# One decoder layer on eight cores: output stores of 128 rows, and the last weight chunk loaded in two halves

## The chip, the cores and the metric

The kernel runs on 8 cores of one Trainium2 chip as one launch. The metric is the device time of the slowest core in microseconds (us). Eight cores work on 64 tokens each and read the same weights; they do not speak to each other. All times below are in us unless marked otherwise.

## What is computed

The reference is one layer of a hybrid decoder over 512 tokens of width 1024, in float32:

```python
x = x + 0.5 * swiglu(rms_norm(x, g1), wg1, wu1, wd1)          # 1024 -> 2816 -> 1024
z = rms_norm(x, g_mix) @ w_in                                 # 1024 -> 512 pool | 512 q | 128 k | 128 v
x = x + concat[rms_norm(pool(z)), rms_norm(attention(z))] @ w_out
x = x + 0.5 * swiglu(rms_norm(x, g2), wg2, wu2, wd2)
gate = sigmoid(rms_norm(x, g_ple) @ w_ple_gate)               # 1024 x 1024
x = x + gate * (p @ w_ple_proj)                               # the output, 512 x 1024
```

`pool` is a causal mean over windows of 2, 4, 8 and 16 tokens less the token itself, with one 128x128 map per group. `attention` has 8 heads over 2 key heads, a window of 128 tokens, normalised q and k and a learned sink per head. The change concerns the last two lines alone.

## The kernel before

Each core holds its 64 tokens and, for the attention window, the 128 before them. The weights, 160 chunks of 128 x 1024 floats (512 KB) each, are streamed from HBM by SyncE (SP) into a ring of slots in SBUF, most of them two chunks to a DMA, the last ones singly. The table `LOADS` (lines 86 to 112) lists for each DMA its chunk, how many chunks it takes and after how many used chunks (`w_used`) its slot is free. `load` (L353 to L361) waits for that count, and issues the DMA with a semaphore of its slot. SP executes its instructions in order, so after the last load come the stores of the output, each behind its wait.

In the last stage, the tokens lie in `x_nat` as 128 rows of 512 floats: row q holds the left half (columns 0 to 511) of token q, and row 64 + q its right half. The output in HBM is `out`, 64 rows of 1024 floats. The gate product (lines 1123 to 1139) takes the last 8 chunks, 152 to 159, in two parts of four. In each part the first two chunks (n = 0, 1) hold the weights of columns 0 to 255 of each half, two k tiles to a chunk. The chunk n = 2 holds four k tiles of columns 256 to 383, and n = 3 four k tiles of columns 384 to 511. PE waits for a chunk once (`raw_ready`, L1127), and then does its 8 matmuls, 4 k tiles times 2 halves, each of which stands as two records in the profile. So the last chunk, 159, completes the third piece of the gate.

`PIECES` (L351) are the three column ranges 0 to 255, 256 to 383 and 384 to 511. For each, ScalarE takes the sigmoid (L572), once w_used reaches 158, 159 and 160, VectorE multiplies with the projection (L803) and adds to `x_nat` (L804), which raises `out_ready`. SP waits for `out_ready` and issues two stores, one for rows 0 to 63 and one for rows 64 to 127 (L370 to L374), so there are six: two of 64 rows x 1 KB and four of 64 rows x 512 B. At its end SP waits until all six have landed (L375, shown as L139 in the profile).

Of the kernel before, what the change touches and what calls it, by code (L numbers as in the profile page):

```python
# [24 lines left out]
P = 128  # L25
# [16 lines left out]
COLS = 512  # L42

CHUNK = 1024
# [37 lines left out]
CHUNKS = C_PLE + KD  # L82
# [3 lines left out]
def slot_plan():  # L86

    done = {x: C_DOWN1 + i + 1 for i, x in enumerate(DOWN_ORDER)}
    pair_bytes = 2 * 2 * TOK * 4
    free = [(0, i, 2) for i in range(0, RAW_SLOTS, 2)]  # L90
    for e in range(ACT_SLOTS):
        last_pair = ((e + 1) * CHUNK * 4 - 1) // pair_bytes
        free.append((max(done[half, j] for half in range(2) for j in range(last_pair + 1)), RAW_SLOTS + e, 1))
    free += [(C_MIX, RAW_SLOTS + ACT_SLOTS + e, 1) for e in range(HI_LATE)]
    slot, signal, turn, loads, count = [], [], [], [], [0] * (RAW_SLOTS + ACT_SLOTS + HI_LATE)
    while len(slot) < CHUNKS:
        c = len(slot)
        when, i, n = best = min(free)
        free.remove(best)
        singly = n == 2 and (c < SINGLES or c >= CHUNKS - SINGLES_LATE)  # L100
        for k in range(n if singly else 1):
            count[i + k] += 1
            width = 1 if singly else n
            loads.append((c + k, width, when))
            slot += [i + k + j for j in range(width)]
            signal += [i + k] * width
            turn += [count[i + k]] * width
        free.append((c + n, i, n))
    return slot, signal, turn, loads


SLOT, SIGNAL, SLOT_TURN, LOADS = slot_plan()
# [24 lines left out]
def layer(nc, weights, x_in, consts_in, out):  # L137
    es = ExitStack()
    with es:  # L139
# [3 lines left out]
        def sem(name):  # L143
            return es.enter_context(nc.semaphore(name))
# [13 lines left out]
        def at(name, shape, offset, dt=F32):  # L158
            return nc.alloc_sbuf_tensor_at(name, shape, dt, offset=offset)
# [18 lines left out]
        raw, lo = [], []  # L178
# [21 lines left out]
        s = at("s", [P, QP, TOK], h_at + 6144)  # L200
# [26 lines left out]
        x_nat = at("x_nat", [P, COLS], h_at)  # L227
# [18 lines left out]
        row_sq = stat[:, 44:48]  # L246

        raw_loaded = [sem(f"raw_loaded{i}") for i in range(len(ring))]
        x_loaded = [sem(f"x_loaded{i}") for i in range(2)]
        consts_loaded = sem("consts_loaded")  # L250
        memsets, mask_rounded = sem("memsets"), sem("mask_rounded")
# [34 lines left out]
        ple_gate, out_ready, out_stored = sem("ple_gate"), sem("out_ready"), sem("out_stored")  # L286
# [13 lines left out]
        def raw_ready(c):  # L300

            return raw_loaded[SIGNAL[c]], 16 * SLOT_TURN[c]
# [16 lines left out]
        def unit_first(u):  # L319
            return C_GU2 + 2 * KD * u  # L320

        def unit_done(u, j):

            if u == 2:
                return C_LAST + (j + 1) * (C_DOWN2 - C_LAST) // 2
            return unit_first(u) + max(i for i, (jj, _) in enumerate(unit_uses(u)) if jj == j) + 1

        def side_rows(side):
            return slice(side * OWN, (side + 1) * OWN)
# [21 lines left out]
        PIECES = (slice(0, GROUP), slice(GROUP, GROUP + P), slice(GROUP + P, COLS))  # L351

        @block.sync  # L353
        def _(sp):
            def load(c, n, when):

                if when:
                    sp.wait_ge(w_used, when)
                src = weights[c * P * CHUNK:(c + n) * P * CHUNK].rearrange("(p n) -> p n", p=P)
                dst = twice[SLOT[c] // 2][:] if n == 2 else raw[SLOT[c]]  # L360
                sp.dma_start(dst, src).then_inc(raw_loaded[SIGNAL[c]], 16)  # L361

            middle = TABLE_ROOM + HALF * TOK
            sp.dma_start(table_x[:, 0:middle], x_in[:, 0:middle]).then_inc(x_loaded[0], 16)
            sp.dma_start(table_x[:, middle:], x_in[:, middle:]).then_inc(x_loaded[1], 16)
            for c, n, when in LOADS:
                if c == RAW_SLOTS:
                    sp.dma_start(consts[:], consts_in).then_inc(consts_loaded, 16)
                load(c, n, when)
            for n, cols in enumerate(PIECES):  # L370
                sp.wait_ge(out_ready, n + 1)
                for side in range(2):
                    sp.dma_start(out[:, side * COLS + cols.start:side * COLS + cols.stop],
                                 x_nat[side_rows(side), cols]).then_inc(out_stored, 16)  # L374
            sp.wait_ge(out_stored, 2 * 16 * len(PIECES))  # L375

        @block.gpsimd
        def _(pool):
# [429 lines left out]
        def _(pe):  # L808
# [60 lines left out]
            for n, (half, j) in enumerate(DOWN_ORDER):  # L869
                c = C_DOWN1 + n  # L870
# [17 lines left out]
            def tile(dst, x, c, col, n, first, last):  # L888

                return nc.tensor.matmul(dst, x, raw[SLOT[c]][:, col:col + n], start=first, stop=last)  # L890

            def both(dst, x, c, col, n, first, last):

                for side in range(2):
                    ins = tile(dst[side_rows(side), 0:n], x, c, col + side * n, n, first, last)
                return ins
# [39 lines left out]
            for k in range(KD):  # L936
                c = (C_KV0, C_KV1)[k // HALF]
# [72 lines left out]
            for pair in range(2):  # L1010
                cols = slice(pair * P, (pair + 1) * P)
# [21 lines left out]
            for k in range(G):  # L1033
                c = C_WP + k
# [7 lines left out]
            def turn_x(g, ready, turned):  # L1042

                pe.wait_ge(ready, g + 1)
                for j in range(2):
                    ins = turn(bank[X_BANKS[g]][:, j * P:(j + 1) * P], x_nat[:, (2 * g + j) * P:(2 * g + j + 1) * P])
                ins.then_inc(turned, 1)

            for g in range(2):
                for n in range(2):  # L1050
                    c = C_WA + 2 * g + n
# [7 lines left out]
            def fold_squares(n):  # L1059

                pe.wait_ge(xs_paired, n + 1)
                nc.tensor.matmul(bank[FOLD_BANKS[n]][:, 0:1], fold, row_sq[:, 2 * n:2 * n + 1], start=True, stop=True)\
                    .then_inc(xs_summed, 1)
# [19 lines left out]
            for u in range(3):  # L1083
# [3 lines left out]
                for i, (j, k) in enumerate(unit_uses(u)):  # L1087
# [5 lines left out]
                    c = unit_first(u) + i  # L1093
# [13 lines left out]
            for g in range(2):  # L1107
                for n in range(NF // 2):
                    c = C_DOWN2 + g * (NF // 2) + n
# [13 lines left out]
            for part, ks in enumerate(K_GROUPS):  # L1123
                pe.wait_ge(h3_ready, part + 1)
                for n in range(4):
                    c = C_PLE + HALF * part + n
                    pe.wait_ge(*raw_ready(c))  # L1127
                    if n < 2:
                        for j in range(2):
                            k = ks[2 * n + j]  # L1130
                            ins = both(bank[PLE_BANKS[0]], h2_f[:, k, :], c, j * COLS, GROUP, k == 0, k == KD - 1)
                    else:
                        for j, k in enumerate(ks):
                            ins = both(bank[PLE_BANKS[n - 1]], h2_f[:, k, :], c, j * GROUP, P, k == 0, k == KD - 1)
                    ins.then_inc(w_used, 1)
                    if part == 0 and n == 1:
                        turn_x(1, x3_ready, x3_turned)
                    if part == 0 and n == 3:
                        fold_squares(1)
# [116 lines left out]
```

## Time and profile before

| | |
|---|---|
| time, median of 3 runs | 271.65 (271.36 to 271.97) |
| the profiled execution: its time | 270.69 |
| its span, slowest core (core 6) | 268.9 |
| spans of cores 0 to 7 | 267.3, 267.3, 267.6, 267.5, 267.9, 268.7, 268.9, 268.8 |
| PE busy | 258.8 (96% of the span) |
| VectorE, ScalarE busy | 151.3 (56%), 127.5 (47%) |
| DMA, queue of SP | 85.56 MB, 95.1% of 16 engines' span |
| granted TensorE clock, cores 0 to 7 | 0.995 to 0.999 |

The span runs from the first to the last instruction of a core; the execution's own time is 1.8 longer. Times within the span are counted from its start. "SPq" is SP's queue of instructions: a duration there is the time to issue a DMA, not to move its data. The share of the DMA engines is a mean over 16 of them, so one busy engine shows as about 0.06.

### The profile page before, as it was taken

The numbers are of one execution on the slowest core, as the hardware profiler recorded it, in microseconds if no ns is written. First come the engines' busy times: TensorE is split into PE (matmuls) and PEld (weight loads), VectorE is DVE, ScalarE is ACT, GpSimd is POOL, SyncE is SP. The second block draws the span as 40 slices with busy tenths as digits, with TensorE's granted clock in tenths as the row PEclk, the third lists the DMA queues.
The fourth block names the chain that finished last, engine by engine and source line by source line (L and its number), as shares of the span: only waits on it lengthen the run. The fifth ranks groups of instructions, "written<-read, shape, count | busy, mean of one in ns | idle before, by whom it ended". The sixth has DMA issues, their size and how long they took to land.

```text
span 268.8 us, 4531 instructions; the slowest of 8 cores (267.3 to 268.9 us)
## 1 busy us (share of the span) xinstructions
PE 258.8 (96%) x1853; PEld 213.2 (79%) x1853; DVE 151.3 (56%) x253; ACT 127.5 (47%) x226; POOL 2.9 (1%) x11
## 2 busy tenths in 40 slices
PE   8699999999999999999999999999999999999983
PEld 8699999999999999999999995676533336666652
DVE  2698998998888888885555256985300101001003
ACT  4887776876767676784444145453203010300031
POOL 0000000000000000000000020000000000000000
PEclk9999999999999999999999999999999999999999
DMA  6999999999999999999999999999999999999931
GB/s 168 312 318 340 340 349 333 329 338 339 343 335 346 317 321 360 332 345 341 344 327 348 341 332 335 324 341 329 334 343 343 331 347 337 336 332 329 338 137 44
DMA packets 14900, 85.85 MB, mean 319 GB/s; under 512 B 1696, under 2 KB 2080, under 8 KB 6816
## 3 DMA queue, kind: packets, MB, share of 16 engines
q1 hardware_dynamic: 14880, 85.56, 95.1%
q8 instruction: 15, 0.25, 0.4%
q14 instruction: 5, 0.04, 0.0%
HBM read 85.29 MB, written 0.26 MB: 318 GB/s over the span
## 4 chain that ended last, share of the span: by engine, by line
PE 77%; DMA 10%; DVE 9%; ACT 1%; issue 1%; SPq 0%; DVEq 0%
PE bank L822 35%; PE bank L890 22%; PE bank L824 16%; DMA twice<-in_weights 10%; DVE lo L594 3%; PE bank L829 1%; DVE window L669 1%; PE bank L976 1%; PE bank L1002 1%; DVE window L678 1%; ACT hi L407 0%; DVE stat L715 0%; DVE gate_up L620 0%; DVE gate_up L625 0%; PE bank L1021 0%
## 5 line engine op out<-in xcount | busy, mean ns | idle before, releaser
L822 PE MATMUL bank<-h,hi 128*128 128x384 f32 x352 | 98.5, 359 | 2.6 <-ACT hi L423 2.3
L594 DVE TENSOR_TENSOR lo<-twice,hi 128x1024 fp32r<-128x1024 f32 x66 | 80.3, 1223 | 15.9 <-ACT hi L407 15.5
L824 PE MATMUL bank<-h,lo 128*128 128x192 f32 x352 | 85.2, 252 | 0.0
L407 ACT ACTIVATE hi<-twice 128x1024 fp32r<-128x1024 f32 x65 | 68.0, 1052 | 17.3 <-PE bank L824 15.8
L822 PEld LDWEIGHTS bank<-h,hi 128*128 128x128 f32 x352 | 65.7, 188 | 3.3 <-ACT hi L423 2.5
L824 PEld LDWEIGHTS bank<-h,lo 128*128 128x128 f32 x352 | 65.7, 191 | 0.0
L822 PE MATMUL bank<-act,hi 128*128 128x384 f32 x176 | 50.1, 359 | 0.0
L890 PE MATMUL bank<-twice,h_f 128*64 128x512 f32 (+4 forms) x292 | 49.0, 450 | 1.0 <-DMA twice<-in_weights 0.6
L824 PE MATMUL bank<-act,lo 128*128 128x192 f32 x176 | 44.1, 250 | 0.0
L890 PEld LDWEIGHTS bank<-twice,h_f 128*64 128x64 f32 (+1 forms) x292 | 22.4, 140 | 22.2 <-issue 18.3
L824 PEld LDWEIGHTS bank<-act,lo 128*128 128x128 f32 x176 | 33.6, 191 | 0.0
L822 PEld LDWEIGHTS bank<-act,hi 128*128 128x128 f32 x176 | 33.1, 188 | 0.0
L791 DVE SCALAR_TENSOR_TENSOR act_nat<-bank,stat,gate_s 128x512 f32<-128x512 f32 (+1 forms) x3 | 2.1, 707 | 33.7 <-PE bank L890 33.7
L436 ACT ACTIVATE part_lo<-bank 128x384 f32<-128x384 f32 x22 | 10.7, 484 | 12.4 <-PE bank L824 12.4
L890 PE MATMUL bank<-twice,act 128*64 128x256 f32 x128 | 15.1, 381 | 0.0
L620 DVE TENSOR_TENSOR gate_up<-bank,part_lo 128x384 f32<-128x384 f32 x22 | 12.2, 555 | 5.1 <-ACT part_lo L436 4.9
L625 DVE TENSOR_TENSOR gate_up<-gate_up,rstd 128x384 f32<-128x384 f32 x22 | 12.3, 558 | 3.5 <-DVE gate_up L620 0.6
L443 ACT ACTIVATE silu<-gate_up 128x192 f32<-128x192 f32 x22 | 8.0, 364 | 11.1 <-DVE gate_up L625 11.1
L890 PEld LDWEIGHTS bank<-twice,act 128*64 128x64 f32 x128 | 9.0, 137 | 4.9 <-issue 0.7
L890 PE MATMUL bank<-raw,h_f 128*64 128x512 f32 (+2 forms) x60 | 12.3, 509 | 0.0
L560 ACT ACTIVATE gate_s<-bank,stat 128x512 f32<-128x512 f32 (+1 forms) x3 | 2.0, 651 | 21.2 <-PE bank L890 21.2
L532 ACT ACTIVATE x_sq<-x_nat 128x256 f32<-128x256 f32 x4 | 1.7, 417 | 19.3 <-DVE x_nat L754 19.3
(150 smaller groups left out, 178.3 us busy)
## 6 DMA issues: line engine op xcount, KB each, us to landing
twice<-in_weights SPq DMA_DIRECT2D x63, 1024.0 KB, 26.6
raw<-in_weights SPq DMA_DIRECT2D x20, 512.0 KB, 20.0
twice<-in_weights SPq DMA_DIRECT2D x14, 512.0 KB, 14.4
consts<-in_consts SPq DMA_DIRECT2D x1, 576.0 KB, 34.2
table_x<-in_x SPq DMA_DIRECT2D x1, 412.0 KB, 3.3
table_x<-in_x SPq DMA_DIRECT2D x1, 384.0 KB, 5.5
out<-x_nat SPq DMA_DIRECT2D x2, 64.0 KB, 2.2
out<-x_nat SPq DMA_DIRECT2D x4, 32.0 KB, 1.9
```

Of the source, the lines that this page charges most:

```text
L407: nc.scalar.activation(hi_slot(c)[:], raw[SLOT[c]], ACT.Copy).then_inc(w_hi_act, 1)
L436: nc.scalar.activation(part_lo[:], psum[:, 2 * b:2 * b + 2, TOK:2 * TOK], ACT.Copy).then_inc(gu_copied, 1)
L443: nc.scalar.activation(silu[:], gate_up[:, 0, :], ACT.Silu).then_inc(silu_done, 1)
L594: nc.vector.tensor_tensor(lo[SLOT[c]][:], raw[SLOT[c]], f32(hi_slot(c)[:]), ALU.subtract)\
L620: link(nc.vector.tensor_tensor(gate_up[:], psum[:, 2 * b:2 * b + 2, 0:TOK], part_lo[:], ALU.add))
L625: nc.vector.tensor_tensor(gate_up[:], gate_up[:], rstd1[:].unsqueeze(1).broadcast_to([P, 2, TOK]), ALU.mult).then_inc(gu_scaled, 1)
L669: link(nc.vector.tensor_tensor(window[g][:], last[:, :, length - widths[g]:length], last[:, :, length - widths[g] - back:length - back], A ...
L678: nc.vector.scalar_tensor_tensor(own, own, 1.0 / POOL_WINDOWS[g], near_x[:, :, NEAR:NEAR + OWN], ALU.mult, ALU.subtract).then_inc(window_r ...
L822: ins = nc.tensor.matmul(dst[:, 0:2 * TOK], w[0], x.rearrange("p a t -> p (a t)"), start=first, stop=False)
L824: ins = nc.tensor.matmul(dst[:, 0:TOK], w[1], x[:, 0, :], start=False, stop=last)
L829: return nc.tensor.transpose(dst, src, ident[rows, rows])
L890: return nc.tensor.matmul(dst, x, raw[SLOT[c]][:, col:col + n], start=first, stop=last)
```

## The change

Two edits. First, each of the three pieces is stored by one DMA. `out` is seen as (side, token, column), 2 x 64 x columns, and all 128 rows of `x_nat` go there at once. Second, chunk 159 is loaded by two DMAs of 128 rows x 512 floats, with a semaphore each: the first half holds k tiles 0 and 1 of its four, the second half 2 and 3. PE waits for the first half ahead of the first matmul, and for the second ahead of the third k tile (j = 2).

```diff
+        last_half = sem("last_half")
@@ load
                 if when:
                     sp.wait_ge(w_used, when)
+                if c == CHUNKS - 1:
+                    row = weights[c * P * CHUNK:(c + 1) * P * CHUNK].rearrange("(p n) -> p n", p=P)
+                    sp.dma_start(raw[SLOT[c]][:, 0:COLS], row[:, 0:COLS]).then_inc(last_half, 16)
+                    sp.dma_start(raw[SLOT[c]][:, COLS:], row[:, COLS:]).then_inc(raw_loaded[SIGNAL[c]], 16)
+                    return
@@ the stores
             for n, cols in enumerate(PIECES):
                 sp.wait_ge(out_ready, n + 1)
-                for side in range(2):
-                    sp.dma_start(out[:, side * COLS + cols.start:side * COLS + cols.stop],
-                                 x_nat[side_rows(side), cols]).then_inc(out_stored, 16)
-            sp.wait_ge(out_stored, 2 * 16 * len(PIECES))
+                sp.dma_start(out.rearrange("q (s n) -> s q n", s=2)[:, :, cols], x_nat[:, cols]).then_inc(out_stored, 16)
+            sp.wait_ge(out_stored, 16 * len(PIECES))
@@ the gate product on PE
-                    pe.wait_ge(*raw_ready(c))
+                    pe.wait_ge(*((last_half, 16) if c == CHUNKS - 1 else raw_ready(c)))
 ...
                         for j, k in enumerate(ks):
+                            if c == CHUNKS - 1 and j == 2:
+                                pe.wait_ge(*raw_ready(c))
                             ins = both(bank[PLE_BANKS[n - 1]], h2_f[:, k, :], c, j * GROUP, P, k == 0, k == KD - 1)
```

The end of SP's instructions before. The names are the target and the source of each DMA, the numbers the shape of the target in elements; `twice_55` is the slot pair of chunks 158 and 159.

```order
L361 DMA twice_70<-in_weights 128x1024 [waits w_used] x2
L361 DMA twice_54<-in_weights 128x1024 [waits w_used] x2
L361 DMA twice_55<-in_weights 128x1024 [waits w_used] x2
L373 DMA out<-x_nat 64x256 [waits out_ready]
L373 DMA out<-x_nat 64x256
L373 DMA out<-x_nat 64x128 [waits out_ready]
L373 DMA out<-x_nat 64x128
L373 DMA out<-x_nat 64x128 [waits out_ready]
L373 DMA out<-x_nat 64x128
L139 UNCONDITIONAL_BRANCH [waits out_stored]
```

The same place of SP's instructions after the change:

```order
L367 DMA twice_70<-in_weights 128x1024 [waits w_used] x2
L367 DMA twice_54<-in_weights 128x1024 [waits w_used] x2
L367 DMA twice_55<-in_weights 128x1024 [waits w_used]
L362 DMA twice_55<-in_weights 128x512 [waits w_used]
L363 DMA twice_55<-in_weights 128x512
L378 DMA out<-x_nat 2x64x256 [waits out_ready]
L378 DMA out<-x_nat 2x64x128 [waits out_ready] x2
L139 UNCONDITIONAL_BRANCH [waits out_stored]
```

One load has become two, and six stores three, each with a wait of its own and a target of three levels. No instruction moves on PE, ScalarE or VectorE; PE has one wait more, inside the last chunk.

## Rows read from the trace of the kernel before

**Rows 1.** The page's DMA packets and DMA issues: count, KB each, us to landing

```profile
DMA packets 14900, 85.85 MB, mean 319 GB/s; under 512 B 1696, under 2 KB 2080, under 8 KB 6816
...
twice<-in_weights SPq DMA_DIRECT2D x63, 1024.0 KB, 26.6
raw<-in_weights SPq DMA_DIRECT2D x20, 512.0 KB, 20.0
twice<-in_weights SPq DMA_DIRECT2D x14, 512.0 KB, 14.4
consts<-in_consts SPq DMA_DIRECT2D x1, 576.0 KB, 34.2
table_x<-in_x SPq DMA_DIRECT2D x1, 412.0 KB, 3.3
table_x<-in_x SPq DMA_DIRECT2D x1, 384.0 KB, 5.5
out<-x_nat SPq DMA_DIRECT2D x2, 64.0 KB, 2.2
out<-x_nat SPq DMA_DIRECT2D x4, 32.0 KB, 1.9
```

**Rows 2.** The chain that ended last, core 6: start, duration, what

```profile
245.35 17.80 DMA twice<-in_weights
...
263.19 1.12 PE bank L890 x16
...
264.33 0.38 ACT open_s L572
...
264.73 0.30 DVE open_s L803
...
265.05 0.29 DVE x_nat L804
```

**Rows 3.** Timeline of SP's queue (start, duration): core 6, its last store alone, core 0

```profile
263.26 3.93 SPq L373 DMA_DIRECT2D out<-x_nat  x6
...
266.60 0.60 SPq L373 DMA_DIRECT2D out<-x_nat  x1
...
261.88 3.73 SPq L373 DMA_DIRECT2D out<-x_nat  x6
```

**Rows 4.** Waits of SP's queue from 245 on, core 6: total, times, longest

```profile
SPq L373 <- DVE x_nat L804: 16.4, 1, 16.4
...
SPq L139 <- DMA out<-x_nat: 1.3, 1, 1.3
```

**Rows 5.** Span and granted clock of core 0

```profile
core 0: 267.3 us, clock 0.995
```

**Rows 6.** Windows of core 6: length, five engines' busy time (count), clock, DMA share, GB/s

```profile
261.00:262.00 1.00, 0.84 (x10) 0.32 (x6) 0.00 (x0) 0.57 (x2) 0.00 (x0) 1.00 0.08 33
...
264.00:264.50 0.50, 0.28 (x6) 0.04 (x2) 0.11 (x1) 0.17 (x1) 0.00 (x0) 1.00 0.07 16
264.50:265.00 0.50, 0.00 (x0) 0.00 (x0) 0.27 (x1) 0.19 (x1) 0.00 (x0) 1.00 0.48 115
...
264.00:265.80 1.80, 0.28 (x6) 0.04 (x2) 0.70 (x3) 0.37 (x1) 0.00 (x0) 1.00 0.30 73
265.80:268.40 2.60, 0.00 (x0) 0.00 (x0) 0.00 (x0) 0.00 (x0) 0.00 (x0) 1.00 0.21 51
...
268.10:268.40 0.30, 0.00 (x0) 0.00 (x0) 0.00 (x0) 0.00 (x0) 0.00 (x0) 1.00 0.01 2
```

**Rows 7.** Timeline of VectorE at the end, core 6, piece 1

```profile
262.35 0.43 DVE L803 TENSOR_TENSOR open_s<-proj,open_s 128x256 f32<-128x256 f32 x1 [5.05 <-ACT open_s L572]
262.81 0.42 DVE L804 TENSOR_TENSOR x_nat<-x_nat,open_s 128x256 f32<-128x256 f32 x1
```

**Rows 8.** Timeline of PE at the end: core 6's last two chunks, and one of 16 matmuls

```profile
261.95 2.32 PE L890 MATMUL bank<-twice,h_f 128*64 128x128 f32 x32 [0.16 <-DMA twice<-in_weights]
...
258.17 1.09 PE L890 MATMUL bank<-twice,h_f 128*64 128x128 f32 x16 [0.37 <-DMA twice<-in_weights]
```

## The prediction

> **What bounds the kernel now.** First the page's DMA lines [rows 1]: 106 DMAs (63+20+14+1+1+1+2+4), nearly all weights, and a packet count under 512 B of 1696, which is 106 x 16: every DMA of this kernel so far reports its end from 16 DMA engines. Then the chain that ended last on the slowest core, core 6 [rows 2]: the reader is to see that the last weights land at 263.19, that 1.12 of matmuls, one sigmoid and two VectorE operations follow, and that the last piece of the output is ready at 265.34. Then the SyncE queue [rows 3]: the six stores are issued back to back from 263.26, about 0.6 each, the sixth only at 266.60, though its data was ready at 265.34: the queue is 1.26 late. A store lands 1.9 after its issue [rows 1]; the sequencer's own wait agrees (266.60 + 0.60 + 1.3 = 268.5 [rows 3, 4]), and the span ends 0.4 later, at 268.9. On core 0 the same six are issued from 261.88 [rows 3], so it ends earlier (267.3 [rows 5]); its last store waits for the queue too. All times are of one profiled execution, which took 270.69 with a span of 268.9. The median of the runs shown is 271.65; I add my differences to that.
>
> **Part 1, the stores: what goes.** Three of six issues of 0.6. If nothing else changed, the third store would be issued as soon as its data is ready, at 265.34 instead of 266.60: 1.26 less on core 6.
>
> **Part 1, what comes.** A new kind of transfer. The order shows its target as 2 x 64 x 256 (or 128) elements where the old ones were 64 x 256: the two halves of a row of `x_nat` stand 2 KB apart in a row of `out`, so the target's outermost count is 2. Every DMA of the profile has 64 or 128 as outermost count on both sides, and ran on 16 engines. No row shows one with 2. Its cost is therefore bounded from both sides. If a DMA is cut into equal shares along the outermost count of both sides, 128 against 2 leaves two shares: 64 packets on each of two engines, where the old store gave four packets to each of 16. If it is cut by rows, all 16 work and the store is as cheap as before. I take two engines: the shape that the instruction carries is the one thing that differs from all 106 DMAs of rows 1.
>
> The Trainium skill, "DMA: Bandwidth & Descriptors", section "Why a DMA increments its semaphore by 16 and not by 1", states this as a rule: the number of engines is the largest up to 16 that divides the outermost counts of both sides. By it this is 2. No run here has shown it, and the 16 completions of each DMA in rows 1 fit it without proving it.
>
> What two engines cost. Prices for one packet come from windows of core 6 [rows 6], as DMA share x 16 engines x length, divided by the packets in it. The two first stores (128 packets of 1 KB) fall in 264.00 to 265.80: 0.30 x 16 x 1.80 / 128 = 0.068. The other four (256 packets of 512 B) in 265.80 to 268.40: 0.21 x 16 x 2.60 / 256 = 0.034. That is with 16 engines drawing on 64 rows at once, at 15 GB/s for each busy engine. A nearly lone engine, in 261.00 to 262.00, moved 33 GB/s at a share of 0.08, which is 26 GB/s: 0.040 for 1 KB and 0.020 for 512 B. Each of the two engines now gets 64 packets of 1 KB and then 64 + 64 of 512 B:
> - lone-engine pace: 64 x 0.040 + 128 x 0.020 = 5.1
> - pace of the old stores: 64 x 0.068 + 128 x 0.034 = 8.7
>
> I take 6.4, on the side of the lone engine: two are nearer to one than to sixteen, and the row of the lone engine is of 4 and 8 KB packets, so small ones should run somewhat below its rate.
>
> Where it starts and ends. Piece 1 is ready at 263.23 [rows 7] and its store is issued at 263.26, as before. Its data began to move 1.2 later: the share is 0.07 in 264.00 to 264.50 and 0.48 in the next half microsecond [rows 6]. Data of the last old store was out by 268.10 (share 0.01 from there [rows 6]), 0.4 ahead of its landing. So: 263.26 + 1.2 + 6.4 + 0.4 + 0.4 = 271.7, which is 2.8 more than 268.9. Stores 2 and 3 are issued at about 264.2 and 265.3, so their packets are in line at 265.4 and 266.5, before those ahead of them (264.5 + 2.6 at least, 267.1, for store 1 alone) are done: the two engines never run dry, and when pieces 2 and 3 are ready no longer counts. The break-even is 3.6 of engine time in the place of 6.4: then 263.26 + 1.2 + 3.6 + 0.8 gives the old 268.9.
>
> **Part 2, the last chunk in halves.** What it can give: on core 6 PE does the last two chunks' 32 matmuls in 2.32 [rows 8], of which twice 1.09 is work, so it waits 0.14 for the last landing. With the first half there sooner, PE would go on at once: 0.14 earlier for piece 3, and nothing for pieces 1 and 2. On core 0, whose weights are early, nothing. What it costs: one more issue of about 0.6 on SyncE at 246, ahead of the stores; SyncE then waits 16.4 for piece 1 [rows 4], so that is hidden, and even 16 us late it would be in time. One more wait on PE, with the 8 last matmuls behind it and the last sigmoid behind those: at most the 0.14 back. In my forecast the gain of 0.14 is hidden, since the end is set by the two engines' line: zero.
>
> **Sum:** +2.8 on core 6. Core 5 and 7 are within 0.1 of it in issue times. Core 0 issues its first store 1.4 earlier and stays 1.4 ahead. 271.65 + 2.8 = 274.5. With the ends 5.1 and 8.7: +1.5 and +5.1, 273.2 and 276.8.
>
> **Rivals.**
> - *Two engines at the pace of the old stores.* What speaks for it: all store packets seen took 0.068 and 0.034, and they went to HBM as the new ones do, while the 26 GB/s is a load. Against: they were 16 engines at once. Then 8.7 in the place of 6.4: 276.8.
> - *The stores spread over 16 engines after all, and the change is faster.* Place: SyncE's queue behind piece 3. The third store is issued at 265.34 less the 0.14 of part 2, at 265.2; 1.9 and 0.4 later is 267.5, so -1.4: 270.3. For it: every DMA of the profile ran on 16, the source side still has 128 rows, and the sequencer's time is what the last store waited for. Against: the 2 in the target's shape. It decides if the three stores take less than 3.6 of an engine's time in all; with all 16 engines they take 0.8 (6.4 / 8). The same page of the Trainium skill speaks for it in its "Rules for kernel authors": two transfers to disjoint halves of the partitions should be one of 128; by that alone it would be this case.
> - *16 engines, but the new form costs as much to issue or land as two old ones* (1.2 for an issue, so about 0.6 late, and a landing of 2.2, as the 64 KB stores [rows 1], or more): -0.5 to +0.3, 271.6. Nothing in the rows speaks for it beyond that.
>
> **How the numbers follow.** A measurement of this kernel can tell about 0.2% (0.54) from no change. Two engines, forecast: 0.62, 274.5, own range 273.2 to 276. Two engines at the old pace: 0.20, 276.8. Sixteen engines and a gain: 0.14, 270.3. Sixteen without a gain: 0.04, 271.6. Both cases of two engines are slower by more than 0.2%, and a quarter of the last one is too: slower 0.83, the rest of the last one 0.03, faster 0.14. The range leaves out the two cases of sixteen (0.18) and takes both paces of two with a little at each end: 272.9 to 277.6.
>
> **What would show it.** Step "two engines": from 264.5 on core 6 the DMA share is flat at 2/16, about 0.12, for 5 to 9 us, and the packets under 512 B are 104 DMAs x 16 less 3 x 14 = 1622; with 16 engines they are 1664 and the share has short peaks as now. Step "price": the share's plateau ends at 270.9 (269.6 at the lone pace, 273.2 at the old one), and it moves 40 GB/s at 6.4. Step "issue": three stores at 263.3, 264.2 and 265.3, and the first wait for their end over 4 us. Step "halves": PE's gap before the last matmuls goes, 0.14, and the output's third piece is ready near 265.2, with no effect on the end. The forecast is wrong if the stores land 2 us after issue, and wrong in its size if the plateau ends outside 269.6 to 273.2.

## The result, and the profile after

The changed kernel took 274.91 (median of 3 runs, 273.18 to 275.38) against 271.69 before; by ratio it is 1.0116 of before, 95% interval 1.0076 to 1.0156, so 3.2 slower (2.1 to 4.2). A fourth run, with the cores of one die at a granted clock near 0.82, took 315.41 and is left out of median and ratio. The profiled execution took 274.91, span 273.1.

The page of the changed kernel answers rows 1 first. The store rows have no third number, since the profile found no landing of 16 engines for them:

```profile
DMA packets 14954, 85.85 MB, mean 314 GB/s; under 512 B 1622, under 2 KB 2006, under 8 KB 6870
...
out<-x_nat SPq DMA_DIRECT2D x1, 128.0 KB
out<-x_nat SPq DMA_DIRECT2D x2, 64.0 KB
```

There are 104 DMAs. With 16 completions each there would be 1664 packets under 512 B; there are 42 fewer, 14 for each store. So each store reports its end from two engines. By the rule of the Trainium skill ("DMA: Bandwidth & Descriptors", section "Why a DMA increments its semaphore by 16 and not by 1") this is what 2 x 64 rows should get, and the trace agrees.

The windows of core 0 answer rows 6. Columns are the window and its length, busy time of PE, weight load, VectorE, ScalarE and GpSimd with counts, then clock, DMA share and GB/s:

```profile
263.00:264.00 1.00, 0.00 (x0) 0.00 (x0) 0.16 (x1) 0.00 (x0) 0.00 (x0) 1.00 0.13 32
264.00:265.00 1.00, 0.00 (x0) 0.00 (x0) 0.00 (x0) 0.00 (x0) 0.00 (x0) 1.00 0.12 26
265.00:266.00 1.00, 0.00 (x0) 0.00 (x0) 0.00 (x0) 0.00 (x0) 0.00 (x0) 0.52 0.13 47
...
267.00:268.00 1.00, 0.00 (x0) 0.00 (x0) 0.00 (x0) 0.00 (x0) 0.00 (x0) 0.50 0.14 44
268.00:269.00 1.00, 0.00 (x0) 0.00 (x0) 0.00 (x0) 0.00 (x0) 0.00 (x0) 0.50 0.14 43
269.00:269.80 0.80, 0.00 (x0) 0.00 (x0) 0.00 (x0) 0.00 (x0) 0.00 (x0) 0.50 0.11 33
```

The share is flat at 0.12 to 0.14, which is two of 16 engines, and lasts from 263.0 to about 269.6: 6.6.

The timeline of SP's queue (core 0, core 4) and the wait for the stores at the end (core 4) answer rows 3 and 4:

```profile
261.81 1.87 SPq L378 DMA_DIRECT2D out<-x_nat  x3
...
264.58 1.87 SPq L378 DMA_DIRECT2D out<-x_nat  x3
```

```profile
SPq L139 <- DMA out<-x_nat: 6.3, 1, 6.3
```

```profile
core 0: 270.3 us, clock 0.990
...
core 4: 273.1 us, clock 0.994
...
core 6: 271.0 us, clock 0.993
```

SP is done with its three issues in 1.9 and then waits 6.3 where it waited 1.3. The reader should take one measure from these rows: the span less the issue of the first store. It is 270.3 - 261.81 = 8.5 on core 0 and 273.1 - 264.58 = 8.5 on core 4, and 8.49 to 8.58 on all eight cores. Before, it was 5.36 to 5.64 (core 0 by rows 3 and 5: 5.4). So from the first store's issue to the end it now takes 2.9 to 3.2 longer, core by core.

The spans themselves are a worse guide. Before, core 6 was last; now it is core 4, and its first store comes 2.8 after core 0's. Two operations of ScalarE, on core 0 and then on core 4, show where this arose:

```profile
50.18 0.36 ACT L447 ACTIVATE silu<-gate_up 128x192 f32<-128x192 f32 x1 [0.95 <-DVE gate_up L629]
...
155.91 0.46 ACT L457 ACTIVATE h_f<-table_x 128x192 f32<-128x192 f32 x1 [7.06 <-DVE table_x L647]
```

```profile
50.28 0.37 ACT L447 ACTIVATE silu<-gate_up 128x192 f32<-128x192 f32 x1 [0.69 <-DVE gate_up L629]
...
158.56 0.46 ACT L457 ACTIVATE h_f<-table_x 128x192 f32<-128x192 f32 x1 [7.21 <-DVE table_x L647]
```

Core 4 was 0.1 behind at 50 and 2.65 behind at 156. In between PE never waited on either core, but the same matmul took longer on core 4. From 50 to 155, core 0 and then core 4 (count, total, mean ns of one, idle time):

```profile
L826 PE MATMUL bank<-h,hi 128*128 128x384 f32 x216 | 61.5, 359 | 0.0
```

```profile
L826 PE MATMUL bank<-h,hi 128*128 128x384 f32 x218 | 63.3, 364 | 0.0
```

Why it took longer stays open; the mean granted clock of core 4 is not the lower one (0.994 against 0.990). It is not the change: the lateness is there long before the stores, and one to three cores that end 2 to 3 later than the rest turn up in most executions of the kernel before and of the kernels below, not the same ones each time (nor all for this reason: core 0 of e10 was 2.7 late by 31). I therefore read the stages from first store to end, and the verdicts from the ratios.

### The profile page after: what moved, and what is told of

Its sections match the earlier page's. It is cut to its first block, busy times and chain, and to the rows that moved or that the text cites. A ratio compares the mean times of both kernels' runs of the same rounds, so it can differ in the third digit from the quotient of the medians.

```text
span 273.1 us, 4529 instructions; the slowest of 8 cores (269.9 to 273.1 us)
## 1 busy us (share of the span) xinstructions
PE 261.6 (96%) x1853; PEld 217.0 (79%) x1853; DVE 151.2 (55%) x253; ACT 127.8 (47%) x226; POOL 2.9 (1%) x11
## 2 busy tenths in 40 slices
DMA packets 14954, 85.85 MB, mean 314 GB/s; under 512 B 1622, under 2 KB 2006, under 8 KB 6870
## 4 chain that ended last, share of the span: by engine, by line
PE 83%; DVE 6%; DMA 5%; ACT 2%; SPq 1%; issue 1%; DVEq 0%
PE bank L826 35%; PE bank L894 28%; PE bank L828 16%; DMA twice<-in_weights 5%; PE bank L833 2%; DVE window L673 1%; SPq L367 1%; PE bank L980 1%; PE bank L1006 1%; DVE window L682 1%; ACT L445 0%; DVE lo L598 0%; ACT hi L411 0%; DVE stat L719 0%; PE bank L1025 0%
## 5 line engine op out<-in xcount | busy, mean ns | idle before, releaser
L826 PE MATMUL bank<-h,hi 128*128 128x384 f32 x352 | 100.2, 363 | 1.3 <-DVE lo L598 0.8
L826 PE MATMUL bank<-act,hi 128*128 128x384 f32 x176 | 51.1, 364 | 0.0
L894 PE MATMUL bank<-twice,h_f 128*64 128x512 f32 (+4 forms) x292 | 48.2, 449 | 0.0
```

The lines of the kernel that those rows point to most:

```text
L826: ins = nc.tensor.matmul(dst[:, 0:2 * TOK], w[0], x.rearrange("p a t -> p (a t)"), start=first, stop=False)
```

## The experiments

All kernels below are the kernel before with one edit. The table holds what was measured: the time from the first store's issue to the end of the span, over the eight cores of the profiled execution (cores whose third piece came late stand in brackets where they lie outside the rest); packets under 512 B; and the ratio to before, from 7 to 12 runs of each of e1 to e10. e3, e5, e6 and e7 permute the output, so they answer a question and are no replacement.

| kernel | stores | first store to end | packets | ratio (95%) |
|---|---|---|---|---|
| before | 6 of 64 rows | 5.36 to 5.46 (5.56, 5.64) | 1696 | 1 |
| changed kernel | 3, target 2 x 64 | 8.49 to 8.58 | 1622 | 1.0116 (1.0076 to 1.0156) |
| e1 stores only | 3, target 2 x 64 | 8.47 to 8.55 | 1606 | 1.0105 (1.0070 to 1.0139) |
| e2 halves only | 6 of 64 rows | 5.37 to 5.51 | 1712 | 0.9995 (0.9966 to 1.0024) |
| e3 rows | 3, target 128 | 3.26 to 3.40 (3.66 to 4.16) | 1648 | 0.9912 (0.9879 to 0.9946) |
| e5 | 3, target 4 x 32 | 5.42 to 5.54 | 1612 | 1.0030 (1.0005 to 1.0055) |
| e7 | 3, target 8 x 16 | 4.05 to 4.21 (4.57) | 1624 | 0.9981 (0.9948 to 1.0015) |
| e6 | 3, target 16 x 8 | 3.78 to 3.92 (4.45) | 1648 | 0.9935 (0.9909 to 0.9962) |
| e4 two queues | 6 of 64 rows, 2 on ScalarE | 4.29 to 4.57 | 1696 | 0.9960 (0.9932 to 0.9988) |
| e8 four stores | 4 of 64 rows, 1 on ScalarE | 3.97 to 4.30 | 1664 | 0.9960 (0.9932 to 0.9989) |
| e9 first only | piece 1 as 2 x 64 | 5.88 to 6.07 | 1666 | 1.0026 (0.9982 to 1.0070) |
| e10 third only | piece 3 as 2 x 64 | 6.00 to 6.08 (6.20) | 1666 | 1.0041 (1.0012 to 1.0069) |

### Each half of the change alone

e1 has the stores of the change, with the last chunk loaded as before:

```diff
-                for side in range(2):
-                    sp.dma_start(out[:, side * COLS + cols.start:side * COLS + cols.stop],
-                                 x_nat[side_rows(side), cols]).then_inc(out_stored, 16)
-            sp.wait_ge(out_stored, 2 * 16 * len(PIECES))
+                sp.dma_start(out.rearrange("q (s n) -> s q n", s=2)[:, :, cols], x_nat[:, cols]).then_inc(out_stored, 16)
+            sp.wait_ge(out_stored, 16 * len(PIECES))
```

> Only the stores are changed (2 x 64 rows in one DMA per piece); the last chunk is loaded by one DMA as before. Theory (two engines carry all store data): as the changed kernel, 2.5 to 3.5 slower than before; DMA share flat near 2/16 for 6.5 us after the first store; packets under 512 B: 103 DMAs x 16 less 42 = 1606. Rival (the halves of the last chunk cost something too): at least 1 faster than the changed kernel.

e2 has the edits to `load` and to the waits of PE, and the six stores of before.

> Only the last chunk is loaded in two halves; six stores as before. Theory: 0 to 0.15 faster than before, not measurable, since TensorE waited only 0.14 for the last landing. Rival (halves carry part of the loss): over 0.5 slower.

e1 is as slow as the changed kernel, e2 is not to be told from before, by ratio or by stage. So the loss is in the stores. In e1 core 6 was one whose last weights came late, so it shows a second thing. Its store issues and the last VectorE operation, and then the same of core 0, from the timelines:

```profile
262.43 2.60 SPq L372 DMA_DIRECT2D out<-x_nat  x3
```

```profile
264.21 0.29 DVE L802 TENSOR_TENSOR x_nat<-x_nat,open_s 128x128 f32<-128x128 f32 x1
```

```profile
262.20 1.90 SPq L372 DMA_DIRECT2D out<-x_nat  x3
```

```profile
263.25 0.29 DVE L802 TENSOR_TENSOR x_nat<-x_nat,open_s 128x128 f32<-128x128 f32 x1
```

Piece 3 was ready 2.1 after the first store's issue on core 6, and 1.3 after it on core 0. Both ended 8.5 after it (spans 270.9 and 270.7). When piece 3 is ready no longer counts, which is why loading the last chunk in halves could bring nothing here.

### How many engines

In e3 the target is one level of 128 rows, at the price of a permuted output (the lines taken out are those of e1):

```diff
+                sp.dma_start(out.rearrange("q (s n) -> (q s) n", s=2)[:, cols], x_nat[:, cols]).then_inc(out_stored, 16)
```

> One store of 128 rows per piece, but to a target of one level: row r of x_nat goes to the r-th half row of the output, so the output's halves are permuted; bytes and packet sizes are the same. Outermost counts are 128 on both sides. Theory (the count of engines is all that costs): 16 engines, the last store issued when piece 3 is ready, landing about 2 later: 1.0 to 1.4 faster than before. Rival (one store of 128 rows is dearer to issue or to land than two of 64): no faster than before, or slower.

e5, e7 and e6 walk the same 128 half rows in three levels, with 4, 8 and 16 as outermost count (here 4):

```diff
+                sp.dma_start(out.rearrange("q (s n) -> (q s) n", s=2).rearrange("(b a) n -> a b n", a=4)[:, :, cols],
+                             x_nat[:, cols]).then_inc(out_stored, 16)
```

> One store of 128 rows per piece, its target walked as 4 x 32 rows: row r of x_nat goes to half row (r mod 32) x 4 + r / 32 of the output, so the output is permuted; bytes and packet sizes are the same. Theory (engines = the largest number up to 16 that divides both outermost counts, here 4): packets under 512 B are 103 x 16 less 3 x 12 = 1612; a DMA share near 4/16; from the first store's issue to the end of the span 1.2 + 32 x 0.042 + 64 x 0.0235 + 0.8 = 4.9, against 5.4 before and 8.5 with two engines: 0.5 faster than before. Rival (any three-level target is slow, whatever its outermost count): 7 or more from first issue to end.

> The same with the target walked as 8 x 16 rows (output permuted). Theory: 8 engines, 103 x 16 less 3 x 8 = 1624 packets under 512 B. Each store takes 16 packets per engine, 0.67 and 0.38, less than the gaps between the stores, so only the last counts: 3.6 to 3.8 from first issue to end. Rival (three-level form): 7 or more.

> The same with the target walked as 16 x 8 rows (output permuted). Theory: 16 engines, 1648 packets under 512 B, and the end 3.3 to 3.5 after the first store's issue, as with the one-level target of 128 rows: about 2 faster than before. Rival (the three-level form itself costs time at issue or landing): 0.5 or more later than the one-level target of 128 rows.

The packet counts, from the pages of e5, e7 and e6, are the expected ones to the last packet (103 x 16 = 1648, less 3 x 12, less 3 x 8, less 0):

```profile
DMA packets 14816, 85.85 MB, mean 318 GB/s; under 512 B 1612, under 2 KB 1996, under 8 KB 6732
```

```profile
DMA packets 14828, 85.85 MB, mean 319 GB/s; under 512 B 1624, under 2 KB 2008, under 8 KB 6744
```

```profile
DMA packets 14852, 85.85 MB, mean 322 GB/s; under 512 B 1648, under 2 KB 2032, under 8 KB 6768
```

So 2, 4, 8 or 16 engines are taken, as the outermost count of the target says, with the same rows, bytes and packet sizes. Of the times, all four expectations missed, none of them on the side of its rival but e6's. With 4 engines I had 4.9 and measured 5.4 to 5.5: the change would still have been no gain, 0.3% slower. With 8 I had 3.6 to 3.8 and measured 4.1 to 4.2. The windows of e5, core 0, show the reason for the first (its first store was issued at 261.46):

```profile
262.50:263.00 0.50, 0.00 (x0) 0.00 (x0) 0.29 (x1) 0.00 (x0) 0.00 (x0) 1.00 0.14 23
263.00:263.50 0.50, 0.00 (x0) 0.00 (x0) 0.00 (x0) 0.00 (x0) 0.00 (x0) 1.00 0.22 47
263.50:264.00 0.50, 0.00 (x0) 0.00 (x0) 0.00 (x0) 0.00 (x0) 0.00 (x0) 0.89 0.28 86
...
265.00:265.50 0.50, 0.00 (x0) 0.00 (x0) 0.00 (x0) 0.00 (x0) 0.00 (x0) 0.50 0.29 86
```

For each busy engine that is 23 / (0.14 x 16) = 10 and 47 / (0.22 x 16) = 13 GB/s at first and 86 / (0.28 x 16) = 19 later. The changed kernel had a slow start too: 32 / (0.13 x 16) = 15 and 26 / (0.12 x 16) = 14 GB/s in its first two microseconds, 47 / (0.13 x 16) = 23 in the third. I had priced the 1 KB packets of e5 at the later pace of the changed kernel.

The third miss is for the rival of e6: with 16 engines, three levels end 0.5 later than one level (3.8 to 3.9 against 3.3 to 3.4, cores with a late third piece aside). The view of the store line shows where. e3, core 2, then e6, core 0:

```profile
L372 SPq DMA_DIRECT2D out<-x_nat x3: 333/344/348, 264.3 to 265.7; - x3
...
DMA to landing us min/median/max: 1.5/1.6/1.7
```

```profile
L372 SPq DMA_DIRECT2D out<-x_nat x3: 567/588/657, 261.7 to 263.0; - x3
...
DMA to landing us min/median/max: 2.1/2.3/2.5
```

An issue is 0.34 in the one and 0.59 in the other (minimum, median, maximum in ns), and the landing counted from the issue 1.6 and 2.3. The stores of 64 rows took 0.6 and 1.9 before [rows 1, 3]. In e3 a busy engine also moved more, 227 / (0.70 x 16) = 20 GB/s in the fullest half microsecond of core 0, where 16 engines on 64 rows moved 15 [rows 6]. The miss of e7 is about as large as e6's, and may be the same. In e6 the rows also go to other places of the output than in e3, so that it is the three levels is likely, but not shown. The window of e3:

```profile
263.50:264.00 0.50, 0.00 (x0) 0.00 (x0) 0.35 (x2) 0.09 (x1) 0.00 (x0) 1.00 0.70 227
```

The fourth miss is e3's: 1.0 to 1.4 faster expected, 2.4 (1.5 to 3.3) by ratio and 2.1 by the stage (3.3 against 5.4). I had taken the 1.26 by which the last store was late on core 6. On core 0 of the kernel before the last store is issued at 265.0 and piece 3 is ready at 263.23, which is 1.8; with 0.3 less for the landing that is the 2.1:

```profile
262.94 0.29 DVE L804 TENSOR_TENSOR x_nat<-x_nat,open_s 128x128 f32<-128x128 f32 x1
...
L373 SPq DMA_DIRECT2D out<-x_nat x6: 546/595/596, 261.9 to 265.0; - x6
```

### Stores on 16 engines beside one on two

e9 stores piece 1 alone by the new form; e10 does it with piece 3 alone, by `n in (2,)`. The rest of the loop stays, and SP waits for `5 * 16`:

```diff
+                if n in (0,):
+                    sp.dma_start(out.rearrange("q (s n) -> s q n", s=2)[:, :, cols], x_nat[:, cols]).then_inc(out_stored, 16)
+                    continue
 ...
```

> Only piece 1 is stored by one DMA with a target of 2 x 64 rows; pieces 2 and 3 by two stores of 64 rows each, on 16 engines. Theory (the wide stores wait in line on the two engines behind the narrow one): the two engines are busy with 64 packets of 1 KB for 3.5 from 1.2 after its issue; the other stores, issued up to 2.5 after it, have 16 packets of 512 B on each engine, so the end is 1.2 + 3.5 + 16 x 0.0235 + 0.8 = 5.9 after the first issue. Rival (a store on other engines passes by, and only its own size counts): 2.54 + 2.3 = 4.8. Packets under 512 B: 105 x 16 less 14 = 1666.

> Only piece 3 is stored by one DMA with a target of 2 x 64 rows; the four stores before it have 64 rows and 16 engines. Theory: it is issued 2.5 after the first store, its data starts 1.2 later and takes 64 x 0.0235 = 1.5, so the end is 6.0 after the first issue, if the slow packets seen in the first two microseconds of the changed kernel's stores belong to the first store of 1 KB rows. Rival (they come with every store on few engines): 6.4 or more.

The timeline of SP's queue, core 0 of e9, then core 0 of e10, with their spans:

```profile
262.21 0.69 SPq L373 DMA_DIRECT2D out<-x_nat  x1
262.95 2.43 SPq L376 DMA_DIRECT2D out<-x_nat  x4
...
core 0: 268.2 us, clock 0.997
```

```profile
264.83 2.46 SPq L376 DMA_DIRECT2D out<-x_nat  x4
267.34 0.61 SPq L373 DMA_DIRECT2D out<-x_nat  x1
...
core 0: 270.9 us, clock 0.991
```

e9 ends 268.2 - 262.21 = 6.0 after its first issue (5.9 expected), e10 270.9 - 264.83 = 6.1 (6.0 expected). The other cores agree: 5.88 to 6.07 in e9, 6.00 to 6.08 in e10 and 6.20 on one whose third piece was late. The rival's 4.8 was too low: it left out that the first store by itself needs 1.2 + 3.5 + 0.8 = 5.5, whatever the others do. What tells for shared engines is the rest, 0.4 to 0.6, about the time of 16 small packets on each of the two (16 x 0.0235 = 0.4), and the end of e9's data, on core 0:

```profile
265.50:266.00 0.50, 0.00 (x0) 0.00 (x0) 0.00 (x0) 0.00 (x0) 0.00 (x0) 1.00 0.78 194
266.00:266.50 0.50, 0.00 (x0) 0.00 (x0) 0.00 (x0) 0.00 (x0) 0.00 (x0) 0.98 0.39 118
266.50:267.00 0.50, 0.00 (x0) 0.00 (x0) 0.00 (x0) 0.00 (x0) 0.00 (x0) 0.50 0.14 43
267.00:267.50 0.50, 0.00 (x0) 0.00 (x0) 0.00 (x0) 0.00 (x0) 0.00 (x0) 0.50 0.05 14
```

From 266.5 the share is that of two engines, while the others are done. So the work of later stores on the two adds to the first one's. Whether their packets wait behind it or are taken in turn with it, these runs don't tell. In e10 the packets were not slow, though they too went to two engines.

### Versions with the reference's output that beat both

e4 leaves the stores at 64 rows and lets ScalarE, idle after its last sigmoid, issue the second store of pieces 2 and 3:

```diff
-                for side in range(2):
+                for side in range(2 if n == 0 else 1):
@@ ScalarE, after the last sigmoid
+            for n, cols in enumerate(PIECES):
+                if n:
+                    act.wait_ge(out_ready, n + 1)
+                    act.dma_start(out[:, COLS + cols.start:COLS + cols.stop], x_nat[OWN:P, cols]).then_inc(out_stored, 16)
```

> Stores of 64 rows as before, but the second store of pieces 2 and 3 is issued by ScalarE after its last sigmoid, the other four by SyncE. Output is the reference's. Theory (the sixth store waited 1.26 for SyncE's queue): the last stores are both issued at about piece 3 ready, so 0.9 to 1.3 faster than before. Rival (the two queues' stores get in each other's way at issue, or ScalarE's issue is slow): within 0.3 of before.

e8 stores pieces 2 and 3 together, by two stores of 64 rows x 1 KB that SyncE and ScalarE issue at the same time:

```diff
                 sp.wait_ge(out_ready, n + 1)
+                if n == 1:
+                    continue
+                last = slice(GROUP, COLS) if n else cols
-                for side in range(2):
+                for side in range(1 if n else 2):
-                    sp.dma_start(out[:, side * COLS + cols.start:side * COLS + cols.stop],
-                                 x_nat[side_rows(side), cols]).then_inc(out_stored, 16)
-            sp.wait_ge(out_stored, 2 * 16 * len(PIECES))
+                    sp.dma_start(out[:, side * COLS + last.start:side * COLS + last.stop],
+                                 x_nat[side_rows(side), last]).then_inc(out_stored, 16)
+            sp.wait_ge(out_stored, 4 * 16)
@@ ScalarE, after the last sigmoid
+            act.wait_ge(out_ready, 3)
+            act.dma_start(out[:, COLS + GROUP:], x_nat[OWN:P, GROUP:]).then_inc(out_stored, 16)
```

> Four stores of 64 rows x 1 KB on 16 engines: the two of piece 1 on SyncE as before, then pieces 2 and 3 together once piece 3 is ready, rows 0 to 63 on SyncE and rows 64 to 127 on ScalarE. Output is the reference's. Theory (what the last store waits for is the queue of issues, not the data): both last stores are issued when piece 3 is ready, landing 2.2 later, so the end is 2.5 to 2.7 after piece 3 is ready, against 4.1 before and 3.1 with ScalarE taking two small stores; 1.4 to 1.6 faster than before. Rival (holding piece 2 back makes the last stores bigger and late): 3.1 or more after piece 3 is ready.

Both are 0.4% faster than before, 1.1 (0.3 to 1.8). By the stage e4 is 0.8 to 1.1 faster, close to the 0.9 to 1.3 expected, but not as I had reasoned: its last store is not issued when piece 3 is ready. Core 2, stores of SP:

```profile
L373 SPq DMA_DIRECT2D out<-x_nat x4: 549/668/771, 264.7 to 266.8; - x4
```

Piece 3 was ready at 266.07, but SP's fourth issue began at 266.8, 0.7 late where it was 1.8 on core 0 before: four issues of 0.67 from 264.7 still fill the queue. e8 has three, and ends 2.6 to 2.9 after piece 3 is ready (2.5 to 2.7 expected), against 3.0 to 3.2 in e4 and 3.8 to 4.1 before on the cores whose weights were early. By the stage it is 1.1 to 1.4 faster than before (1.4 to 1.6 expected). The two ratios don't tell e4 and e8 apart.

## Why the prediction was right, step by step

- *Two engines.* Right. The packet count forecast for two engines, 1622, is the one measured, the share's plateau is 2/16, and e5, e6 and e7 show that it is the outermost count of the target that does it, and not three levels or 128 rows.
- *The engines' time, 6.4.* Measured 6.6 on core 0, with some luck. The 128 packets of 512 B on each engine took 3.0 (two engines at 43 GB/s are 22 each, 0.024 for a packet), near the lone-engine end of 2.6. The 64 packets of 1 KB took the rest, about 3.6, or 0.056 each, midway between 0.040 and 0.068. I had bounded both, but named one value for the sum. Shared out as it stands between its bounds, 6.4 is 3.2 and 3.2: the small packets were cheaper by 0.2 and the large ones dearer by 0.4, and the two misses partly cancel. The slow start behind the second one was in none of my terms.
- *Start and end.* 1.2 from issue to data and 0.8 from data to the end held: 261.81 + 1.2 is 263.0, where the share begins, and 269.6 + 0.7 is the span, 270.3.
- *The two engines never run dry.* Right. The share stays at two engines without a gap, and e1's core 6 got piece 3 0.7 later than core 0, counted from each one's first issue, and lost nothing.
- *The break-even at 3.6.* Fits the nearest case: with four engines the end was 5.5, so the data took about 3.5 (less 1.2 and 0.8), where before had 5.4 in all.
- *The halves at zero.* Right for the time. The gap of 0.14 that I expected to see go, I can't judge: no core of e2 or of the changed kernel had its third piece as late as core 6 had before.
- *Which core is last.* Missed. I had core 6 stay last, with core 0 ahead of it by 1.4. Core 6's last weights were not late this time, it ended at 271.0 (forecast 271.7), and core 4 was last with 273.1, for its slower matmuls between 50 and 155. The difference of 2.8 for the two kernels was still close to the 3.2 measured, since it was made from the stage and not from the spans. Of the missing 0.4, 0.2 is the engines' time. The other 0.2 is the base: core 6, with its late third piece, took 5.6 from first store to end before, where cores without one took 5.4.
- *The gain in the rival.* The rival of 16 engines was priced at 1.4 less. With the form that the change has, 16 engines (e6) gave 1.8 less (1.0 to 2.5), and with a one-level target (e3) 2.4 less (1.5 to 3.3). The queue was 1.8 late on the cores whose weights were early, where I had priced core 6's 1.26, and that the landing gets 0.3 shorter for 128 rows in one level was in none of my terms.

## What to carry to other kernels

Before merging stores, read the outermost count of both sides as the instruction carries them: a target of 2 x 64 rows puts a DMA of 128 rows on two of 16 engines, and what later stores bring to these two is added to it. At a kernel's end, count the issues that stand in the queue between the last data and its store; a second engine that is idle can issue half of them, or two pieces can share a store. When the slowest core changes from run to run, measure the stage on every core from an event inside it, here the first store's issue. And before a late core is put down to one wait in its chain, compare the same operation on two cores at several times: here that leads to the matmuls between 50 and 155.

## What the runs showed of the hardware that I had not expected

- The sequencer's issue of a store of 128 rows to a one-level target took 0.34 (e3), of 64 rows 0.6 (before), and of 128 rows in three levels 0.53 to 0.59 (the changed kernel, e6); the landings were 1.6, 1.9 and, in e6, 2.3 after the issue.
- The first packets of the first store were slow on few engines: 14 to 15 GB/s for a busy engine in the first two microseconds of the changed kernel and 10 to 13 in the first one of e5, then 19 to 23. It is not the form of the store alone, since at 14 to 15 GB/s an engine had moved some 29 of the first store's 64 KB in two microseconds, and the pace rose within the same store. Nor is it something that the other cores do at that moment: core 4, 2.8 later, shows nearly the same three windows as core 0 (below). In e10, whose first stores were the old ones, the store on two engines met its price without this. What makes the start slow stays open.

```profile
265.80:266.80 1.00, 0.00 (x0) 0.00 (x0) 0.13 (x1) 0.00 (x0) 0.00 (x0) 1.00 0.15 33
266.80:267.80 1.00, 0.00 (x0) 0.00 (x0) 0.00 (x0) 0.00 (x0) 0.00 (x0) 1.00 0.11 26
267.80:268.80 1.00, 0.00 (x0) 0.00 (x0) 0.00 (x0) 0.00 (x0) 0.00 (x0) 1.00 0.13 47
```
